# Squares of the prefix passes' norms summed on GpSimd, and GpSimd's weight loads placed along the schedule

## The chip, the cores and the metric

The kernel runs on the 8 cores of one Trainium2 chip, the same program on each, with no exchange between them. The metric is the device time in microseconds (us) of the slowest core, as the median of several runs. PE is TensorE, DVE is VectorE, ACT is ScalarE, POOL is GpSimd, SP is SyncE, which issues DMAs.

## The reference

One layer of a hybrid decoder block on x of 4 x 4096 x 2048 (float32). Cut to what matters:

```
h = rms_norm(x, norm_w)                       # needs the sum of squares over 2048 channels
proj = h @ w_in                               # u, v, z_a | z_b, xBC, dt | gates
y_a = silu(z_a) * u * (tril(W_s) @ layer_norm(v) + b_s)       # in chunks of 128 positions
xbc = silu(causal_depthwise_conv(xBC))        # -> xs, B, C
states = einsum('bclgn,bclgkp->bcgkpn', B, x * decay_to_end)  # one state per chunk
y_b = grouped_rms_norm((scan over chunks of states, B, C + d_skip * xs) * silu(z_b))
x = x + (sum of sigmoid gates * [y_a, y_b] @ w_branch) @ w_out
out = rms_norm(x, final_norm_w)
```

The scan runs over the whole sequence, so a core that computes the second half of a sequence needs the state at its middle.

## The kernel before

Each core takes half of one sequence, 2048 positions, in four main passes of 512 positions (p = 4 to 7). Ahead of them stand four prefix passes (p = 0 to 3) over the first 2048 positions of the sequence, which only build the scan's state; a flag multiplies it by 0 or 1 according to the core's half. x is held with the channels on the partitions, as 16 tiles of 128x512 a pass.

**Order of work.** A planner (plan_prefix, plan_main, plan_norm) gives every unit a beat, one beat being one block of 16 matmuls of 128x512 on PE, and sorts the units; every engine then goes through the same sorted list and takes out its own units, in that order, with semaphore waits between engines. An engine never overtakes: what waits holds up all behind it on that engine.

**A prefix pass** has 24 blocks, eight groups g of x 2g, x 2g+1 and B g, one block a beat (pj, L646). Each block's PSUM bank is evicted by ACT (ev: L874, L875, L878, L883), convolved by DVE with three instructions (tp, L1155: cacc = xpre * w + cacc, both tiles in SBUF, 128x512 float32), and put through SiLU by ACT (si, L939). For each group PE transposes the result (tr, L727, L728; it waits for the SiLU of the group's B), DVE copies it and multiplies it by the decay (tv, L1171, L1172), PE forms the state product (st, L741; it waits for the decayed x), and DVE adds it to the state (hc, L1201, L1205). Early in a pass stand the dt product (da, L692) and a chain of small steps on ACT and DVE (L823, L1078, L838, L844 and others). In its second half DVE also scales the next pass's x (sc, L1043, 16 times).

**The norm.** During pass p - 1 the norm of pass p is made. For each of 16 tiles ACT squares x into one of two bf16 buffers sqp (sq, L808); for p up to 4, PE multiplies the buffer by a matrix of ones (nx, L624), adding over the 16 tiles in bank 5; ACT's square k waits for nx k - 2. Then ACT makes the reciprocal root from the bank (rs, L814 and L816), which the scaling L1043 needs. For p above 4, in the main passes, DVE adds the squares up in float32 instead (na, L1056), splits the sum into two bf16 halves (L1059, L1061), and two matmuls (L618) sum it over the partitions and broadcast it.

**Weights.** A ring of 8 slots holds one block of 128x2048 each, loaded by DMAs that GpSimd issues, 800 in all: load i waits until block i - 8 has been used (L558). After the first loads and the constants GpSimd has nothing else to do until five multiplications of the last output (L595). SP issues the DMAs of x and of the output.

Of the kernel before, what the change touches and what calls it, by code (L numbers as in the profile page):

```python
# [9 lines left out]
ALU = mybir.AluOpType  # L10
# [9 lines left out]
NSLOT = 8  # L20
# [89 lines left out]
def plan_norm(pl, p, t_sq, step_sq, t_sc, step_sc):  # L110
    for k in range(16):
        pl.put(t_sq + k * step_sq, "sq", p, k)
        if p > 4:
            pl.put(t_sq + 0.6 + k * step_sq, "na", "x", p, k)
        if p <= 4 or k == 15:
            pl.put(t_sq + 1.2 + k * step_sq, "nx", p, k)
        pl.put(t_sc + k * step_sc, "sc", p, k)
    pl.put(t_sq + 1.3 + 15 * step_sq, "rs", p)


def plan_main(pl, p):
# [97 lines left out]
def make_schedule():  # L219
    pl = Plan()  # L220
    plan_norm(pl, 0, -20.0, 0.5, -9.0, 0.5)
    pl.put(0.1, "su")
    pl.put(8.6, "k0", 0)
    pl.put(8.7, "k0", 1)
    pl.put(10.0, "kc")
    for p in range(4):
        plan_prefix(pl, p)
    for p in range(4, 8):
        plan_main(pl, p)

    for beat, _, u in sorted(pl.items):
        if u[0] == "sc" and u[1] < 4:
            pl.put(beat + 0.3, "xl", u[1] + 1, u[2])
        if u[0] == "sq" and u[1] > 4:
            pl.put(pass_start(u[1] - 1) + 98.2 + 2 * u[2], "xs", u[1], u[2])
        if u[0] == "ev" and u[2] == "o":
            b, d = pass_start(u[1]), u[3]
            pl.put(b + 130.0 + 4 * d if d < NRS else b + 161.5 + d - NRS, "xr", u[1], d)
    return pl.order(), {u: beat for beat, _, u in pl.items}


# [5 lines left out]
WEIGHTS = []  # L247
# [54 lines left out]
def bank_plan():  # L302
    held, at, free = {}, {}, {}
    for u in SCHED:
        k = u[0]
        if k in ("pj", "ch", "vv", "mx", "k0", "ac", "cb", "yn", "tr", "st"):

            banks = [min((0, 1, 2, 3, 4, 7), key=lambda b: given_back_beat(held[b]) if b in held else -100.0)]
        elif k in ("yf", "yd"):
            banks = [5, 6]  # L310
        elif k == "nf" or k == "nx" and u[2] == (0 if u[1] <= 4 else 15):
            banks = [5]
        elif k == "da":
            banks = [6]
        else:
            continue
        at[u], free[u] = banks[0], []
        for b in banks:
            if b in held and bank_given_back(held[b]) not in free[u]:
                free[u].append(bank_given_back(held[b]))  # L320
            held[b] = u
    return at, free
# [5 lines left out]
class Signals:  # L328
# [18 lines left out]
    def at(self, kind, *key):  # L347
        return self.sem(kind), (self.known[(kind,) + key] if self.known else 1)
# [9 lines left out]
def _build(known):  # L358
# [11 lines left out]
    with ExitStack() as es:  # L370
# [80 lines left out]
        homes.append(xdec[:].rearrange("p c n -> p (c n)").bitcast(F32))  # L451
        residual = [xt[:, i, :] for i in range(NXT)] + [gz[:, 0, :], gz[:, 1, :], gmx[:], cbs[:], e2[:, 1, :]]
        nacc = {"x": e2[:, 0, :], "o": yac[:, 1, :]}
        fsq = [sqp[:, 0, :], sqp[:, 1, :], hb0[:, 0:512], hb0[:, 512:1024]]

        bs_bc = dec[:, 0:2, :].rearrange("p a (g t) -> p (a g) t", g=4)
# [96 lines left out]
        def gpsimd(e):  # L553
            def load(i):
                p, name, n = WEIGHTS[i]
                if i >= NSLOT:
                    e.wait_ge(*at(*weight_given_back(WEIGHTS[i - NSLOT])))
                e.dma_start(out=ring[:, i % NSLOT, :], in_=wn[block_of(name, n)]).then_inc(  # L558
                    *on("w%d" % (i % NSLOT), WEIGHTS[i], by=16))
# [24 lines left out]
            for g in range(8):  # L584
                e.affine_select(out=WgT[:, g, :], in_=WgT[:, g, :], pattern=[[1, 128]], compare_op=ALU.is_ge,
                                fill=0.0, base=0, channel_multiplier=-1).then_inc(*on("const", "WgT", g))
            for i in range(NSLOT, len(WEIGHTS)):
                load(i)

            for d in range(16):  # L590
                if fo_by_pool(7, d):
# [6 lines left out]
        def tensor(e):  # L598
# [11 lines left out]
            for u in SCHED:  # L610
                k = u[0]
                if k == "nx":
                    _, p, kc = u
                    if p > 4:
                        bank(u)
                        e.wait_ge(*at("nh", "x", p))
                        for j in range(2):
                            m = e.matmul(pb(5), lhsT=ones[:], rhs=sqp[:, j, :], start=(j == 0), stop=(j == 1))  # L618
                        m.then_inc(*on("nx", p, kc))
                    else:  # L620
                        if kc == 0:
                            bank(u)
                        e.wait_ge(*at("sqp", p, kc))
                        e.matmul(pb(5), lhsT=ones[:], rhs=sqp[:, kc % 2, :], start=(kc == 0), stop=(kc == 15)).then_inc(  # L624
                            *on("nx", p, kc))
# [168 lines left out]
        def scalar(e):  # L794
            for u in SCHED:
                k = u[0]
                if k == "sq":
                    _, p, kc = u
                    e.wait_ge(*at("xl%d" % u[2], u[1]))
                    if p > 4:  # L800

                        e.wait_ge(*(at("na", "x", p, kc - 2) if kc >= 3 else at("yn", p - 1, 7) if kc else at("yv", p - 1, 7)))
                    elif kc >= 2:
                        e.wait_ge(*at("nx", p, kc - 2))
                    elif p:
                        e.wait_ge(*at("nx", p - 1, 14 + kc))
                    dst = nacc["x"] if p > 4 and kc == 0 else sqp[:, kc % 2, :]
                    e.activation(out=dst, in_=xtile(u), func=AF.Square).then_inc(*on("sqp", p, kc))  # L808
                elif k == "rs":
                    _, p = u  # L810
# [604 lines left out]
```

## Time and profile before

| | us |
|---|---|
| median of 3 runs (3137.24 to 3139.23) | 3137.32 |
| span of the profiled execution, core 2, the slowest | 3157.9 |
| spans of the other cores in it | 3116.1 to 3141.6 |
| PE busy in it | 3012.0 |
| DVE, ACT, GpSimd busy | 1639.9, 1406.1, 441.3 |
| first dt product (da) of pass 1, 2 and 3 | 148.41, 252.03, 355.73 |

Times in the profile are microseconds from the span's start. A row of the order of time gives start, duration, engine, line, operation, output and inputs, how many were merged, and in brackets the idle time of that engine before it and what ended it. Matmuls are pipelined: the distance of their starts tells their cost, not the duration of one. An idle engine matters only where the work it delays sets the end.

### The profile page before, as it was taken

The page shows a single profiled execution, that of the slowest core. Times are in us where ns is not written, and L with a number is a line of the kernel's source. Part 1 is how long each engine was busy: PE and PEld are TensorE (multiplying, and loading weights), DVE is VectorE, ACT ScalarE, POOL GpSimd, SP SyncE. Part 2 cuts the span into 40 slices and gives each one's busy share as a digit, 9 for nine tenths or more (in the row PEclk, how much of TensorE's full clock was granted, in tenths as well). Part 3 has the DMA queues.
Part 4 walks back from the last instruction along what each step waited for, and adds up shares of the span by engine and source line. Part 5 has one row for each costly group of instructions (what it writes and reads, how often), then busy time and mean ns, then how long its engine had stood idle before and what let it go on. Part 6 is the DMA issues. An engine that isn't in the chain of part 4 may idle for free.

```text
span 3157.9 us, 49486 instructions; the slowest of 8 cores (3116.1 to 3157.9 us)
## 1 busy us (share of the span) xinstructions
PE 3012.0 (95%) x15646; PEld 1432.6 (45%) x15950; DVE 1639.9 (52%) x2590; ACT 1406.1 (45%) x2819; POOL 441.3 (14%) x828
## 2 busy tenths in 40 slices
PE   6999999999999989999999989999999899999997
PEld 2444444444444444444444434444444344444443
DVE  3887885666521346766221556764214556662114
ACT  5577655667411136566220356664111455761011
POOL 2111111111111111111111111111111111111111
PEclk9999999999999999999999999999999888999998
DMA  9988976989999989898999978989999877989996
GB/s 198 194 148 158 176 127 128 168 152 158 161 184 182 179 173 173 163 173 153 175 184 169 190 160 165 179 161 155 188 179 182 169 145 140 168 166 148 159 172 150
DMA packets 157836, 524.96 MB, mean 166 GB/s; under 512 B 17680, under 2 KB 17936, under 8 KB 153488
## 3 DMA queue, kind: packets, MB, share of 16 engines
q0 software_dynamic: 115344, 419.61, 79.2%
q1 hardware_dynamic: 42240, 102.17, 11.1%
q8 instruction: 136, 2.23, 0.3%
q14 instruction: 116, 0.95, 0.1%
HBM read 924.24 MB, written 17.04 MB: 298 GB/s over the span
## 4 chain that ended last, share of the span: by engine, by line
PE 61%; DVE 14%; ACT 9%; issue 8%; DMA 7%; SPq 1%; DVEq 1%; ACTq 0%; POOL 0%; POOLq 0%
PE ps L646 55%; DVE sb_cacc L1155 5%; PE ps L664 3%; DMA sb_ring<-wn 2%; DMA out<-sb_yac 2%; DMA sb_ybuf<-x_all 2%; ACT sb_dec L979 2%; ACT sb_e L969 1%; DVE sb_scT L1234 1%; ACT sb_cacc L878 1%; ACT L969 1%; ACT sb_dec L985 1%; DMA sb_dec<-acd 1%; SPq L506 1%; DVE sb_hT L1043 1%
## 5 line engine op out<-in xcount | busy, mean ns | idle before, releaser
L646 PE MATMUL ps<-sb_hT,sb_ring 128*128 128x512 bf16 x7745 | 1770.9, 383 | 26.5 <-ACT sb_gz L890 8.8
L646 PEld LDWEIGHTS ps<-sb_hT,sb_ring 128*128 128x128 bf16 x7936 | 773.3, 98 | 935.9 <-issue 87.8
L558 POOL DMA_DIRECT2D sb_ring<-wn x800 | 425.0, 533 | 2671.3 <-PE ps L646 2276.8
L1155 DVE SCALAR_TENSOR_TENSOR sb_cacc<-sb_xpre,sb_cols,sb_cacc 128x512 f32<-128x512 f32 x672 | 503.0, 750 | 261.0 <-ACT sb_cacc L878 212.5
L646 PE MATMUL ps<-sb_ybuf,sb_ring 128*128 128x512 bf16 x2010 | 450.3, 379 | 2.0
L1132 DVE TENSOR_TENSOR sb_dec<-sb_dec,ps 128x512 f32<-128x512 f32 x128 | 88.0, 687 | 596.9 <-PE ps L646 596.9
L646 PE MATMUL ps<-sb_vm,sb_ring 128*128 128x512 bf16 x1753 | 393.1, 380 | 2.3
L895 ACT ACTIVATE sb_dec<-ps,sb_cols 128x512 f32<-128x512 f32 x128 | 87.9, 687 | 689.1 <-PE ps L646 689.0
L646 PEld LDWEIGHTS ps<-sb_ybuf,sb_ring 128*128 128x128 bf16 x2048 | 200.1, 98 | 241.9
L646 PEld LDWEIGHTS ps<-sb_vm,sb_ring 128*128 128x128 bf16 x1792 | 174.3, 98 | 205.8 <-issue 2.3
L664 PE MATMUL ps<-sb_ring,sb_hT 128*128 128x512 bf16 x996 | 253.4, 407 | 12.0 <-DMA sb_ring<-wn 8.2
L878 ACT ACTIVATE sb_cacc<-ps,sb_cols 128x512 f32<-128x512 f32 x224 | 175.4, 783 | 0.0
L664 PEld LDWEIGHTS ps<-sb_ring,sb_hT 128*128 128x128 bf16 x1024 | 103.6, 103 | 139.1 <-issue 62.3
L979 ACT ACTIVATE sb_dec<-sb_dec,sb_acum 128x128 f32<-128x128 f32 x512 | 163.1, 390 | 1.3
L875 ACT COPY sb_xpre<-ps 128x512 f32<-128x512 f32 x224 | 130.0, 581 | 0.0
L939 ACT ACTIVATE sb_BTg<-sb_cacc 128x512 bf16<-128x512 f32 x64 | 40.3, 629 | 155.8 <-DVE sb_cacc L1155 155.7
L1201 DVE TENSOR_TENSOR sb_H<-sb_H,sb_edec 128x256 f32<-128x256 f32 x160 | 67.0, 419 | 82.0 <-ACT sb_Hbf L957 81.2
L939 ACT ACTIVATE sb_xTg<-sb_cacc 128x512 bf16<-128x512 f32 x128 | 77.9, 628 | 54.0 <-DVE sb_cacc L1155 53.5
L1205 DVE TENSOR_TENSOR sb_H<-sb_H,ps 128x256 f32<-128x256 f32 x160 | 67.3, 421 | 46.4 <-DVE sb_H L1201 24.3
L1273 DVE BATCH_NORM_STATS2 sb_vst<-ps 128x6 f32<-128x512 f32 x64 | 44.6, 698 | 85.3 <-ACT sb_vm L1011 85.3
L957 ACT CAST sb_Hbf<-sb_H 128x256 bf16<-128x256 f32 x128 | 51.0, 399 | 84.7 <-DVE sb_H L1205 84.7
L1172 DVE TENSOR_TENSOR sb_xdec<-ps,sb_w 128x512 bf16<-128x512 bf16 x128 | 87.0, 680 | 0.0
(189 smaller groups left out, 2254.1 us busy)
## 6 DMA issues: line engine op xcount, KB each, us to landing
sb_ring<-wn POOLq DMA_DIRECT2D x800, 512.0 KB, 8.8
sb_dec<-acd SPq DMA_DIRECT2D x32, 1024.0 KB, 10.1
sb_ybuf<-x_all SPq DMA_DIRECT2D x80, 256.0 KB, 15.5
sb_xt<-x_all SPq DMA_DIRECT2D x24, 256.0 KB, 9.2
out<-sb_e SPq DMA_DIRECT2D x24, 256.0 KB, 5.1
out<-sb_yac SPq DMA_DIRECT2D x24, 256.0 KB, 2.6
sb_gz<-x_all SPq DMA_DIRECT2D x16, 256.0 KB, 9.1
sb_cacc<-x_all SPq DMA_DIRECT2D x12, 256.0 KB, 6.8
```

Source lines behind the costliest of these rows:

```text
L558: e.dma_start(out=ring[:, i % NSLOT, :], in_=wn[block_of(name, n)]).then_inc(*on("w%d" % (i % NSLOT), WEIGHTS[i], by=16))
L646: m = e.matmul(pb(b), lhsT=wv[:, kc, :], rhs=rhs[kc], start=(kc == 0), stop=(kc == 15))
L664: m = e.matmul(pb(b), lhsT=hT(p)[:, kc, c * 128:(c + 1) * 128], rhs=wv[:, kk, :], start=(kc == 0), stop=(kc == 15))
L875: e.copy(out=xpre[:, s, 3:515], in_=pb(b)).then_inc(*on("xc", *v))
L878: e.activation(out=cacc[:, m % NCA, :], in_=pb(b), func=AF.Identity, bias=cols[:, C_CB + ci:C_CB + ci + 1], scale=cols[:, C_CW + 96 + ci:C ...
L895: e.activation(out=gat[:, i % 2, h, :], in_=pb(b), func=AF.Sigmoid, bias=cols[:, C_BG + 16 * h + i:C_BG + 16 * h + i + 1], scale=1.0).then ...
L939: e.activation(out=dst, in_=cacc[:, CONV_AT[v] % NCA, :], func=AF.Silu).then_inc(*on("si", *v))
L979: m = e.activation(out=dec[:, hl, cs], in_=dec[:, hl, cs], func=AF.Relu, bias=acum[:, c, 4 * g + hl:4 * g + hl + 1], scale=-1.0)
L1132: e.tensor_tensor(out=gat[:, i % 2, h, :], in0=gat[:, i % 2, h, :], in1=pb(b), op=ALU.mult).then_inc(*on("bm", p, n, i))
L1155: e.scalar_tensor_tensor(out=cacc[:, m % NCA, :], in0=xpre[:, m % NCV, t:t + 512], scalar=cols[:, C_CW + 32 * t + ci:C_CW + 32 * t + ci + ...
L1172: e.tensor_tensor(out=xdec[:, cq, :].rearrange("p c (h n) -> p c h n", h=4), in0=xtk, in1=bc(w2[:, cq, hg], 64), op=ALU.mult).then_inc(*on ...
L1205: e.tensor_tensor(out=H[:, g, :], in0=H[:, g, :], in1=pb(BANK[("st", p, g, c // 2)], c % 2 * 256, c % 2 * 256 + 256), op=ALU.add).then_inc ...
```

## The change

For the norms of passes 1 to 4 the squares no longer go to PE one by one. ACT writes the first square in float32 into a tile that is free in these passes (pacc, the first half of gz), GpSimd adds the 15 others to it (np), copies the sum to bf16 into the first half of sqp, subtracts to get the rest into the second half, and PE sums both over the partitions with two matmuls, as it did for the later norms. The norm of pass 0 stays as it was. The two matmuls and the root stand one beat later than the last nx and the root did.

GpSimd now goes through the sorted list as the other engines do: a unit ld, one beat after the last use of a block, issues the load that takes its slot over. The order of the loads among themselves is the same as before.

```diff
@@ plan_norm
         if p > 4:
             pl.put(t_sq + 0.6 + k * step_sq, "na", "x", p, k)
-        if p <= 4 or k == 15:
-            pl.put(t_sq + 1.2 + k * step_sq, "nx", p, k)
+        elif p:
+            pl.put(t_sq + 0.6 + k * step_sq, "np", p, k)
+        if p == 0 or k == 15:
+            pl.put(t_sq + (2.2 if 0 < p <= 4 else 1.2) + k * step_sq, "nx", p, k)
         pl.put(t_sc + k * step_sc, "sc", p, k)
-    pl.put(t_sq + 1.3 + 15 * step_sq, "rs", p)
+    pl.put(t_sq + (2.3 if 0 < p <= 4 else 1.3) + 15 * step_sq, "rs", p)
@@ make_schedule
+    for beat, _, u in sorted(pl.items):
+        if u[0] == "pj":
+            pl.put(beat + 1.0, "ld", u[1:])
+        elif u[0] == "vv" and u[3] == 3:
+            for q in range(4):
+                pl.put(beat + 1.0, "ld", (u[1], "v", 4 * u[2] + q))
@@ gpsimd
-            for i in range(NSLOT, len(WEIGHTS)):
-                load(i)
+            for u in SCHED:
+                if u[0] == "ld":
+                    if W_AT[u[1]] + NSLOT < len(WEIGHTS):
+                        load(W_AT[u[1]] + NSLOT)
+                elif u[0] == "np":
+                    _, p, k = u
+                    if k:
+                        e.wait_ge(*at("sqp", p, k))
+                        if k > 1:
+                            e.wait_ge(*at("np", p, k - 1))
+                        e.tensor_tensor(out=pacc, in0=pacc, in1=sqp[:, k % 2, :], op=ALU.add).then_inc(*on("np", p, k))
+                    if k == 15:
+                        e.wait_ge(*at("np", p, 15))
+                        e.tensor_copy(out=sqp[:, 0, :], in_=pacc).then_inc(*on("ph0", p))
+                        e.wait_ge(*at("ph0", p))
+                        e.tensor_tensor(out=sqp[:, 1, :], in0=pacc, in1=sqp[:, 0, :], op=ALU.subtract).then_inc(*on("ph", p))
@@ tensor
-                    if p > 4:
+                    if p:
                         bank(u)
-                        e.wait_ge(*at("nh", "x", p))
+                        e.wait_ge(*(at("nh", "x", p) if p > 4 else at("ph", p)))
                         for j in range(2):
                             m = e.matmul(pb(5), lhsT=ones[:], rhs=sqp[:, j, :], start=(j == 0), stop=(j == 1))
@@ scalar
+                    elif p and kc >= 3:
+                        e.wait_ge(*at("np", p, kc - 2))
+                    elif p:
+                        e.wait_ge(*at("nx", p - 1, 15))
                     elif kc >= 2:
                         e.wait_ge(*at("nx", p, kc - 2))
-                    elif p:
-                        e.wait_ge(*at("nx", p - 1, 14 + kc))
-                    dst = nacc["x"] if p > 4 and kc == 0 else sqp[:, kc % 2, :]
+                    dst = sqp[:, kc % 2, :] if p == 0 or kc else nacc["x"] if p > 4 else pacc
```

On GpSimd, the rows before, from the constants on: the loads stand in one run.

```order
L581 MEMSET sb_H 128x2048
L582 MEMSET sb_xdt 128x2048
L585 AFFINE_SELECT sb_WgT<-sb_WgT 128x128 x8
L558 DMA sb_ring<-wn 128x2048 x792
L595 TENSOR_TENSOR sb_cacc<-sb_cacc,sb_yrs 128x512
```

The same engine in the changed kernel, the end of the norm made in pass 0 (L606 is the addition, L567 a load, L609 and L611 the split):

```order
L606 TENSOR_TENSOR sb_gz<-sb_gz,sb_sqp 128x512 x2
L567 DMA sb_ring<-wn 128x2048
L606 TENSOR_TENSOR sb_gz<-sb_gz,sb_sqp 128x512
L567 DMA sb_ring<-wn 128x2048
L606 TENSOR_TENSOR sb_gz<-sb_gz,sb_sqp 128x512
L609 CAST sb_sqp<-sb_gz 128x512
L611 TENSOR_TENSOR sb_sqp<-sb_gz,sb_sqp 128x512
L567 DMA sb_ring<-wn 128x2048 x13
```

Additions now stand between the loads, one or two after each; behind the split 13 loads follow without one, to the next norm.

On ACT, in pass 1, the end of the norm before: an eviction (four rows), a SiLU, the root, the next eviction and a SiLU.

```order
L874 COPY sb_xpre<-sb_halo 128x3
L875 COPY sb_xpre<-ps 128x512
L878 ACTIVATE sb_cacc<-ps,sb_cols 128x512
L883 COPY sb_halo<-sb_xpre 128x3
L939 ACTIVATE sb_xTg<-sb_cacc 128x512
L814 ACTIVATE sb_xrs<-ps 128x512
L816 ACTIVATE sb_xrs<-sb_xrs 128x512
L874 COPY sb_xpre<-sb_halo 128x3
L875 COPY sb_xpre<-ps 128x512
L878 ACTIVATE sb_cacc<-ps,sb_cols 128x512
L883 COPY sb_halo<-sb_xpre 128x3
L939 ACTIVATE sb_BTg<-sb_cacc 128x512
```

The same place in the changed kernel, from the SiLU on (L839 and L841 are the root, L899 to L908 the eviction, L964 the SiLU):

```order
L964 ACTIVATE sb_xTg<-sb_cacc 128x512
L899 COPY sb_xpre<-sb_halo 128x3
L900 COPY sb_xpre<-ps 128x512
L903 ACTIVATE sb_cacc<-ps,sb_cols 128x512
L908 COPY sb_halo<-sb_xpre 128x3
L964 ACTIVATE sb_BTg<-sb_cacc 128x512
L839 ACTIVATE sb_xrs<-ps 128x512
L841 ACTIVATE sb_xrs<-sb_xrs 128x512
```

The root has moved behind the next eviction and the SiLU of a B block.

## Rows read from the trace of the kernel before

**Rows 1.** The page, busy time of each engine, share of the span, instructions.

```profile
PE 3012.0 (95%) x15646; PEld 1432.6 (45%) x15950; DVE 1639.9 (52%) x2590; ACT 1406.1 (45%) x2819; POOL 441.3 (14%) x828
```

**Rows 2.** Stretches: window, length, busy PE, PEld, DVE, ACT, POOL, clock, DMA share, GB/s.

```profile
160.00:205.00 45.00, 43.80 (x248) 21.91 (x254) 35.37 (x64) 35.66 (x80) 5.04 (x10) 0.96 0.74 125
209.00:252.00 43.00, 41.42 (x232) 20.79 (x235) 40.15 (x66) 21.53 (x54) 5.51 (x11) 1.00 1.00 185
```

**Rows 3.** PE's waits from 148.4 to 252 us: total, times, longest.

```profile
PE ps L727 <- ACT sb_BTg L939: 2.4, 1, 2.4
PE ps L741 <- DVE sb_xdec L1172: 1.3, 1, 1.3
PE ps L624 <- ACT sb_sqp L808: 0.4, 1, 0.4
```

**Rows 4.** PE in order of time, pass 1 and the start of pass 2.

```profile
148.41 1.75 PE L692 MATMUL ps<-sb_wdt,sb_vm 128*128 128x32 bf16 x64
...
160.93 0.27 PE L727 MATMUL ps<-sb_ident,sb_xTg 128*128 128x128 bf16 x2 [2.43 <-ACT sb_BTg L939]
...
161.88 5.30 PE L646 MATMUL ps<-sb_vm,sb_ring 128*128 128x512 bf16 x16
...
204.34 0.38 PE L624 MATMUL ps<-sb_sqp,sb_ones 128*128 128x512 bf16 x1
204.56 7.07 PE L646 MATMUL ps<-sb_vm,sb_ring 128*128 128x512 bf16 x31
...
252.03 1.76 PE L692 MATMUL ps<-sb_wdt,sb_hT 128*128 128x32 bf16 x64
```

**Rows 5.** DVE in order of time, pass 1, where it idled for ACT.

```profile
162.65 2.46 DVE L1155 SCALAR_TENSOR_TENSOR sb_cacc<-sb_xpre,sb_cols,sb_cacc 128x512 f32<-128x512 f32 x3 [1.33 <-ACT sb_cacc L878]
...
175.22 2.46 DVE L1155 SCALAR_TENSOR_TENSOR sb_cacc<-sb_xpre,sb_cols,sb_cacc 128x512 f32<-128x512 f32 x3 [0.97 <-ACT sb_cacc L878]
...
181.69 2.46 DVE L1155 SCALAR_TENSOR_TENSOR sb_cacc<-sb_xpre,sb_cols,sb_cacc 128x512 f32<-128x512 f32 x3 [2.29 <-ACT sb_cacc L878]
...
186.01 4.84 DVE L1155 SCALAR_TENSOR_TENSOR sb_cacc<-sb_xpre,sb_cols,sb_cacc 128x512 f32<-128x512 f32 x6 [1.06 <-ACT sb_cacc L878]
...
208.81 2.46 DVE L1155 SCALAR_TENSOR_TENSOR sb_cacc<-sb_xpre,sb_cols,sb_cacc 128x512 f32<-128x512 f32 x3 [3.24 <-ACT sb_cacc L878]
```

**Rows 6.** DVE's groups from 160 to 205 us: busy, mean ns, idle before.

```profile
L1155 DVE SCALAR_TENSOR_TENSOR sb_cacc<-sb_xpre,sb_cols,sb_cacc 128x512 f32<-128x512 f32 x35 | 26.1, 750 | 8.1 <-ACT sb_cacc L878 5.6
...
L1201 DVE TENSOR_TENSOR sb_H<-sb_H,sb_edec 128x256 f32<-128x256 f32 x4 | 1.7, 419 | 0.0
```

**Rows 7.** ACT in order of time, pass 1.

```profile
178.74 1.28 ACT L844 ACT_TABLE_LOAD   x1 [2.50 <-DVE sb_H L1205]
...
204.85 1.28 ACT L814 ACT_TABLE_LOAD   x1 [2.54 <-PE ps L624]
```

**Rows 8.** DVE and POOL in order of time, tail of the kernel.

```profile
3140.95 5.01 DVE L1316 SCALAR_TENSOR_TENSOR sb_cacc<-sb_ybuf,sb_cols,sb_yrs 128x512 f32<-128x512 f32 x3 [3.67 <-ACT sb_yrs L1026]
3140.99 1.26 POOL L595 TENSOR_TENSOR sb_cacc<-sb_cacc,sb_yrs 128x512 f32<-128x512 f32 x1 [31.13 <-ACT sb_yrs L1026]
...
3145.89 3.42 DVE L1316 SCALAR_TENSOR_TENSOR sb_xpre<-sb_ybuf,sb_cols,sb_yrs 128x512 f32<-128x512 f32 x2
3147.05 1.71 POOL L595 TENSOR_TENSOR sb_CTg<-sb_CTg,sb_yrs 128x512 f32<-128x512 f32 x1
...
3149.22 0.74 DVE L1316 SCALAR_TENSOR_TENSOR sb_xTg<-sb_ybuf,sb_cols,sb_yrs 128x512 f32<-128x512 f32 x1
```

**Rows 9.** Pass 0: ACT's wait for x (41 to 103 us), last square, PE behind it.

```profile
ACT sb_sqp L808 <- DMA sb_ybuf<-x_all: 18.7, 11, 3.7
...
98.72 0.63 ACT L808 ACTIVATE sb_sqp<-sb_ybuf 128x512 bf16<-128x512 f32 x1 [2.11 <-DMA sb_ybuf<-x_all]
...
99.72 7.07 PE L646 MATMUL ps<-sb_hT,sb_ring 128*128 128x512 bf16 x31
```

**Rows 10.** The page, DMA issues: count, KB each, us to landing.

```profile
sb_ring<-wn POOLq DMA_DIRECT2D x800, 512.0 KB, 8.8
```

More of the change, by code:

```diff
@@ L310, in bank_plan @@
             banks = [5, 6]
-        elif k == "nf" or k == "nx" and u[2] == (0 if u[1] <= 4 else 15):
+        elif k == "nf" or k == "nx" and u[2] == (0 if u[1] == 0 else 15):
             banks = [5]
@@ L453, in _build @@
         nacc = {"x": e2[:, 0, :], "o": yac[:, 1, :]}
+        pacc = gz[:, 0, :]
         fsq = [sqp[:, 0, :], sqp[:, 1, :], hb0[:, 0:512], hb0[:, 512:1024]]
```

## Prediction

> **What bounds the kernel now.** I read the page first. PE is busy 95% of the span and every other engine about half of it or less [rows 1], so what counts is what holds PE up, and only where the change acts: in the four prefix passes, up to about 459 us. From there on the order of work on every engine is that of before, so a shift gained or lost by then stays to the end. The second view is one whole prefix pass, from one dt product (da) to the next, 148.41 to 252.03 us: 103.6 us [rows 4]. PE's waits in it are short, 2.4 us for the SiLU of a B block, 1.3 us for a decayed x on DVE and 0.4 us for a square [rows 3]. But they stand at the end of the pass and at the start of the next, and the third view, the stretches of a pass, says why: in its second half (209 to 252 us) DVE is busy 40.15 of 43.00 us [rows 2], the rest being gaps between instructions. There DVE is the bound; PE runs ahead of it and meets it in those waits. So a pass ends when DVE's late half ends, and that begins when DVE reaches the convolution at 208.81 us [rows 5]. The question of this change is therefore not PE's matmuls alone, but when DVE enters its late half.
>
> The profiled execution spans 3157.9 us on the slowest core, 0.7% above the median of 3137.3 us of the runs. The page's granted clock is below its usual level only in three slices near the end, far behind the changed passes, so I work out differences inside the prefix passes and add them to the median.
>
> **PE: the matmuls that go.** A norm matmul costs PE 0.22 us (204.34 to 204.56) [rows 4]. Each of four norms goes from 16 to 2: 14 x 0.22 = 3.1 us a pass, 12.3 us in all. The first two of a pass stand before the wait for the B block, which ends at 160.93 us after 2.43 us of idling [rows 4]. ACT and DVE set its end, so these two only lengthen the wait. Twelve remain: 12 x 0.22 = 2.6 us a pass is the most that passes 1 to 3 can gain, 7.8 us.
>
> **GpSimd: the additions that come.** Each norm puts 17 instructions on GpSimd: 15 additions, a cast and a subtraction, all reading SBUF, between about 157 and 205 us of that pass. GpSimd has the time (5.04 us busy of 45.00 [rows 2]). What they do to DVE is shown in one place only, the tail of the kernel, where GpSimd multiplies tiles of the same 128x512 shape beside DVE's scalar_tensor_tensor with two SBUF inputs. While GpSimd works, DVE needs 5.01 us for three and 3.42 us for two, 1.67 to 1.71 us each; once GpSimd has finished, one takes 0.74 us. GpSimd's own go from 1.26 to 1.71 us [rows 8]. So each addition that meets such an instruction delays DVE by 1.67 - 0.74 = 0.93 us. The convolution step L1155 has exactly this form, shape and type.
>
> The Trainium skill (SBUF — State Buffer, Who interferes with whom) says the same as a rule against this change: a DVE instruction with two SBUF inputs contends with a GpSimd instruction that reads SBUF, and the second to issue blocks entirely. The tail rows agree with it. From the per-element figure of the skill (GPSIMD Engine Reference, Elementwise — side-by-side cycle accounting), 512 x 2.6 / 1.2 GHz, my estimate of an undisturbed addition is 1.1 us; with that as the price of a meeting, in place of 0.93, the forecast below would be about 5 us higher.
>
> How many meet? Between 160 and 205 us DVE spends 26.1 us in L1155 and 1.7 us in L1201, both with two SBUF inputs [rows 6]: 27.8 of 45 us, 62%. Of 17 that is 10.5; I take 10, since the first two additions fall where DVE waits for ACT before 162.65 us [rows 5]. So 10 x 0.93 = 9.3 us more for DVE in the first half of each pass. The bounds are 3 and 17 meetings, 2.8 and 15.8 us.
>
> **What DVE can hide.** In the first half DVE idles 1.33, 0.97, 2.29, 1.06 and at last 3.24 us, waiting for ACT [rows 5]. The 1.33 us cannot be filled: ACT comes there straight from the B block that PE waits for as well. Nor can the 2.29 us: the eviction that DVE waits for stands on ACT behind L844, which itself waits 2.50 us for DVE's L1205 [rows 7]; a later DVE makes both later. That leaves 0.97 + 1.06 + 3.24 = 5.3 us. The 3.24 us can be filled because the change moves the reciprocal root (L814, L816) one block later on ACT: before, ACT waited 2.54 us for the last norm matmul and then worked on the root [rows 7], with the next convolution's eviction behind it; now that eviction goes first. The root itself costs ACT what it did; in the full DVE queue the scaling that needs it (L1043) is reached only after the convolution now ahead of it, so I add nothing for the move.
>
> **Sum of a pass, 1 to 3.** DVE enters its late half 9.3 - 5.3 = 4.0 us later than before, and PE's 2.6 us go into longer waits for DVE: the decayed x (L741) and the B block. From there DVE has no idle time to make it good, and the pass ends 4.0 us later. Three passes: +12.0 us.
>
> **Pass 0** is held by something else. ACT waits 18.7 us there for x tiles, and the last square starts only at 98.72 us, when its tile has landed [rows 9]. The PE waits for squares go, but the norm still cannot end earlier. From 99.35 us the last addition, the cast and the subtraction follow one another, at 0.97 (1.67 less DVE's 0.7) to 1.71 us each, 2.9 to 5.1 us; two matmuls more make 102.7 to 104.9 us. Block x9 now runs before them, and the block after it started before at 99.72 + 3.45 = 103.2 us [rows 9]. So -0.5 to +1.7 us; I take 0.
>
> **Weight loads.** The order of the 792 loads is the same; only additions stand between them now, and only in the prefix passes. A load can be held up by two additions, 3.4 us, and by the square they wait for. It lands 8.8 us after its issue [rows 10], and its block is used seven blocks after the one that gave up the slot, 7 x 3.45 = 24 us: some 12 us to spare. No load is among PE's waits of the pass [rows 3]. Cost 0; with the cover gone, each late block would cost PE its lateness.
>
> **TensorE's clock.** After the 2.43 us wait PE's next block takes 5.30 us instead of about 3.6 [rows 4], and the granted clock of that stretch is 0.96 [rows 2]: part of it ran at the lower level, 1.2 instead of 2.4 GHz. Longer waits may bring more such blocks, 1.7 us each, which lie under DVE's path where DVE decides. I leave them to the range.
>
> **Forecast:** 3137.3 + 12.0 = 3149.3 us, slower by 0.4%.
>
> **Rivals.** *First, the gain comes through (faster).* If the additions mostly miss DVE's two-input instructions, at most three meetings a pass, 2.8 us go into the 5.3 us of idle time and PE's 2.6 us stay: 3 x 2.6 = 7.8, 3129.5 us. For it: the additions follow ACT's squares, which are not timed by DVE, and GpSimd has room. Against it: DVE spends 62% of the stretch in the form that the tail shows slowed. *Second, a draw.* With four to seven meetings DVE comes out 4 x 0.93 - 5.3 = -1.6 to 7 x 0.93 - 5.3 = +1.2 us a pass, -5 to +4 us in all, about 3137 us. *Third, all 17 meet (slower still).* 15.8 - 5.3 = 10.5 a pass, 3168.8 us; that needs the convolution to queue without a gap, which a late DVE itself brings nearer. *Fourth, the change doesn't do what it says:* additions wait behind loads, squares behind additions, so the norm would end late and PE would wait for its two matmuls. A pass has about one block (3.45 us) for the last addition, cast and subtraction, 2.9 to 5.1 us of work, so a lateness of up to 1.7 us, 5 us in three passes; it lies inside the cases above. The point between faster and slower is near 5.7 meetings a pass, where 0.93 n = 5.3.
>
> **How the numbers follow.** About 0.2% (6 us) can be told from no change. The forecast, eight to fourteen meetings, has 0.45; still more, 0.08; a draw, 0.25; faster, 0.22. So slower 0.53, same 0.25, faster 0.22. The range goes from the first rival with a little of pass 0's gain, 3128.5 us, to fourteen meetings, 3 x (13.0 - 5.3) = 23 us, 3161 us with pass 0's bound in part. It leaves out some of the first rival and the most of the third.
>
> **What would show it.** Right: in the first half of passes 1 to 3 the mean of L1155's new line rises from 750 ns towards 1000 ns while GpSimd adds, and stays 750 ns in the second half; a pass from da to da takes about 107.6 us instead of 103.6; PE's waits for the decayed x and the B block grow by some 7 us a pass (4.0 us and the 3.1 us of matmuls gone), while those for squares are gone. Wrong: an unchanged mean of L1155, or passes of about 101 us; then the additions do not meet or DVE does not decide. If PE waits for the GpSimd sum at its two matmuls, the fourth rival is at work.

## The result, and the profile after

The changed kernel takes 3158.37 us (median of 6 runs) beside 3138.28 us for the kernel before on the same chip: ratio 1.0055, 95% interval 1.0042 to 1.0068, so 17.3 us slower (13.2 to 21.3). The forecast was +12.0 us, 3149.3 us, in a range of 3128.5 to 3161.0. Executions in which one die ran at a lower granted clock, two of these six among them, are left out of the ratios here and below, which is why the ratio and not the difference of medians is given for every run.

The profiled executions span 3157.9 us (before, core 2) and 3153.6 us (after, core 7). That says nothing of the change: the page of before has three slices with a granted clock of 0.8 near its end, the page of after none. I compare the prefix passes instead, on core 2 of both. The busy line of the page after answers to [rows 1]:

```profile
PE 2991.2 (95%) x15894; PEld 1419.0 (45%) x15894; DVE 1676.3 (53%) x2590; ACT 1406.0 (45%) x2819; POOL 521.8 (17%) x896
```

DVE executes the same 2590 instructions and is busy for 36.4 us more, 9.1 us a prefix pass on average (core 2 there, core 7 here). Its groups in pass 1 of the changed kernel, from 164 to 211 us (GpSimd adding) and from 214 to 261 us (GpSimd only loading), answer to [rows 6]; L1180 is the convolution, before L1155, and L1126 a step on 128x32 whose inputs are both in SBUF, L1101 in the kernel before (last line):

```profile
L1180 DVE SCALAR_TENSOR_TENSOR sb_cacc<-sb_xpre,sb_cols,sb_cacc 128x512 f32<-128x512 f32 x33 | 32.3, 987 | 6.1 <-ACT sb_cacc L903 3.9
L1197 DVE TENSOR_TENSOR sb_xdec<-ps,sb_w 128x512 bf16<-128x512 bf16 x6 | 4.1, 680 | 0.0
L1126 DVE TENSOR_TENSOR sb_aend<-sb_aend 128x32 f32<-128x32 f32 x3 | 1.9, 636 | 0.2
...
L1180 DVE SCALAR_TENSOR_TENSOR sb_cacc<-sb_xpre,sb_cols,sb_cacc 128x512 f32<-128x512 f32 x35 | 26.1, 749 | 2.8 <-ACT sb_cacc L903 0.4
...
L1101 DVE TENSOR_TENSOR sb_aend<-sb_aend 128x32 f32<-128x32 f32 x3 | 0.6, 189 | 0.2
```

The same instruction takes 987 ns on average where GpSimd adds and 749 ns where it doesn't. The product L1197, with one input in PSUM, keeps the 680 ns of before. Single instructions show how it comes about; POOL and DVE, pass 1 after, in order of time (start, duration):

```profile
171.86 1.52 DVE L1126 TENSOR_TENSOR sb_aend<-sb_aend 128x32 f32<-128x32 f32 x1
172.16 1.17 POOL L606 TENSOR_TENSOR sb_gz<-sb_gz,sb_sqp 128x512 f32<-128x512 f32 x1
...
179.54 1.15 POOL L606 TENSOR_TENSOR sb_gz<-sb_gz,sb_sqp 128x512 f32<-128x512 f32 x1 [3.79 <-ACT sb_sqp L833]
179.56 1.68 DVE L1180 SCALAR_TENSOR_TENSOR sb_cacc<-sb_xpre,sb_cols,sb_cacc 128x512 f32<-128x512 f32 x1
...
193.64 0.75 DVE L1180 SCALAR_TENSOR_TENSOR sb_cacc<-sb_xpre,sb_cols,sb_cacc 128x512 f32<-128x512 f32 x1
194.03 1.38 POOL L606 TENSOR_TENSOR sb_gz<-sb_gz,sb_sqp 128x512 f32<-128x512 f32 x1 [0.70 <-ACT sb_sqp L833]
194.50 1.46 DVE L1180 SCALAR_TENSOR_TENSOR sb_cacc<-sb_xpre,sb_cols,sb_cacc 128x512 f32<-128x512 f32 x1
...
201.00 2.02 DVE L1180 SCALAR_TENSOR_TENSOR sb_cacc<-sb_xpre,sb_cols,sb_cacc 128x512 f32<-128x512 f32 x1
201.29 1.17 POOL L606 TENSOR_TENSOR sb_gz<-sb_gz,sb_sqp 128x512 f32<-128x512 f32 x1
```

In the three meetings of 179.54, 194.03 and 201.00 us the convolution ends 0.55 to 0.56 us after the addition does: 179.54 + 1.15 = 180.69 and 179.56 + 1.68 = 181.24; 195.41 and 195.96; 202.46 and 203.02. So it does not run slowly beside GpSimd. It waits until the addition is over and then does its work, 0.2 us shorter than a whole undisturbed one (0.75). A meeting costs the rest of the addition less 0.2 us: here 0.93, 0.71 and 1.27 us. GpSimd itself is rarely held: the median of its 60 additions takes 1148 ns, and 8 take more than 1.25 us, among them the one at 194.03, which started while the convolution of 193.64 was running and took 1.38 us.

Next, whole passes, before (first two rows: passes 1 and 3) and after (last two): window, length, busy PE, PEld, DVE, ACT, POOL, granted clock, DMA share, GB/s.

```profile
148.41:252.03 103.62, 98.90 (x601) 49.72 (x610) 84.12 (x146) 68.13 (x153) 12.66 (x24) 0.98 0.88 160
355.73:457.70 101.97, 97.29 (x600) 49.30 (x609) 84.04 (x146) 67.94 (x154) 12.67 (x24) 1.00 0.85 147
...
152.79:261.23 108.44, 96.19 (x587) 48.10 (x595) 94.34 (x146) 68.00 (x153) 32.35 (x41) 0.98 0.83 158
369.63:478.22 108.59, 96.81 (x587) 47.94 (x595) 94.07 (x146) 68.14 (x154) 32.47 (x41) 0.98 0.73 130
```

DVE's waits for ACT's eviction in the same four passes, in the same order (total us, times, longest):

```profile
DVE sb_cacc L1155 <- ACT sb_cacc L878: 9.6, 6, 3.2
DVE sb_cacc L1155 <- ACT sb_cacc L878: 7.8, 6, 2.3
...
DVE sb_cacc L1180 <- ACT sb_cacc L903: 4.3, 4, 2.3
DVE sb_cacc L1180 <- ACT sb_cacc L903: 4.1, 4, 2.3
```

That closes the account of a pass to within half a microsecond. Pass 1: DVE works 94.34 - 84.12 = 10.2 us more, waits 9.6 - 4.3 = 5.3 us less, 4.9 us in all; the pass is 108.44 - 103.62 = 4.8 us longer. Pass 3: 10.0 us more work, 3.7 us less waiting, 6.3 us; the pass is 6.6 us longer, 0.4 us of it a new wait of the scaling for the root.

PE's waits in pass 1 after answer to [rows 3]:

```profile
PE ps L764 <- DVE sb_xdec L1197: 5.6, 5, 1.3
PE ps L750 <- ACT sb_BTg L964: 4.0, 3, 3.4
PE ps L669 <- ACT sb_cacc L903: 1.8, 1, 1.8
```

11.4 us instead of 4.1: PE has 14 matmuls fewer and loses about what they gave, and the 4.8 us, in waits for DVE and what follows from it.

Over the eight cores, passes 1, 2 and 3 last 103.1, 103.4 and 102.2 us on average before and 108.3, 108.4 and 108.7 after; pass 0 (from the first da to that of pass 1) 110.3 and 111.7. Together +18 us, which is about the slowdown. Nothing behind the prefix passes is needed to explain it.

### The profile page after: what moved, and what is told of

It reads as the page before. It is cut to its first block, busy times and chain, and to the rows that moved or that the text cites. A ratio compares the mean times of both kernels' runs of the same rounds, so it can differ in the third digit from the quotient of the medians.

```text
span 3153.6 us, 49810 instructions; the slowest of 8 cores (3135.1 to 3153.6 us)
## 1 busy us (share of the span) xinstructions
PE 2991.2 (95%) x15894; PEld 1419.0 (45%) x15894; DVE 1676.3 (53%) x2590; ACT 1406.0 (45%) x2819; POOL 521.8 (17%) x896
## 4 chain that ended last, share of the span: by engine, by line
PE 60%; DVE 15%; DMA 11%; issue 7%; ACT 6%; DVEq 1%; SPq 0%; ACTq 0%; POOL 0%; POOLq 0%
PE ps L669 54%; DVE sb_cacc L1180 7%; DMA sb_ring<-wn 5%; PE ps L687 4%; DMA out<-sb_yac 2%; DMA sb_ybuf<-x_all 2%; DMA sb_dec<-acd 2%; DVE sb_xdec L1197 1%; ACT sb_e L994 1%; ACT sb_dec L1004 1%; ACT sb_cacc L903 1%; DVE sb_scT L1259 1%; DVE sb_hT L1068 1%; DVE sb_H L1226 1%; ACT L994 1%
## 5 line engine op out<-in xcount | busy, mean ns | idle before, releaser
L669 PE MATMUL ps<-sb_hT,sb_ring 128*128 128x512 bf16 x7936 | 1774.2, 381 | 18.5 <-ACT sb_gz L915 10.2
L567 POOL DMA_DIRECT2D sb_ring<-wn x800 | 426.5, 534 | 2456.1 <-PE ps L669 2081.3
L1180 DVE SCALAR_TENSOR_TENSOR sb_cacc<-sb_xpre,sb_cols,sb_cacc 128x512 f32<-128x512 f32 x672 | 529.8, 790 | 234.9 <-ACT sb_cacc L903 187.2
L687 PE MATMUL ps<-sb_ring,sb_hT 128*128 128x512 bf16 x1024 | 244.5, 392 | 17.0 <-DMA sb_ring<-wn 15.9
L964 ACT ACTIVATE sb_BTg<-sb_cacc 128x512 bf16<-128x512 f32 x64 | 40.3, 630 | 179.5 <-DVE sb_cacc L1180 179.4
L1226 DVE TENSOR_TENSOR sb_H<-sb_H,sb_edec 128x256 f32<-128x256 f32 x160 | 68.6, 429 | 83.2 <-ACT sb_Hbf L982 82.3
L964 ACT ACTIVATE sb_xTg<-sb_cacc 128x512 bf16<-128x512 f32 x128 | 78.2, 628 | 68.0 <-DVE sb_cacc L1180 67.2
L606 POOL TENSOR_TENSOR sb_gz<-sb_gz,sb_sqp 128x512 f32<-128x512 f32 x60 | 72.9, 1215 | 129.3 <-ACT sb_sqp L833 126.5
L1230 DVE TENSOR_TENSOR sb_H<-sb_H,ps 128x256 f32<-128x256 f32 x160 | 67.4, 421 | 41.6 <-DVE sb_H L1226 24.2
L1197 DVE TENSOR_TENSOR sb_xdec<-ps,sb_w 128x512 bf16<-128x512 bf16 x128 | 87.0, 680 | 0.0
## 6 DMA issues: line engine op xcount, KB each, us to landing
sb_dec<-acd SPq DMA_DIRECT2D x32, 1024.0 KB, 11.5
```

The lines of the kernel that those rows point to most:

```text
L669: m = e.matmul(pb(b), lhsT=wv[:, kc, :], rhs=rhs[kc], start=(kc == 0), stop=(kc == 15))
L687: m = e.matmul(pb(b), lhsT=hT(p)[:, kc, c * 128:(c + 1) * 128], rhs=wv[:, kk, :], start=(kc == 0), stop=(kc == 15))
L964: e.activation(out=dst, in_=cacc[:, CONV_AT[v] % NCA, :], func=AF.Silu).then_inc(*on("si", *v))
L1180: e.scalar_tensor_tensor(out=cacc[:, m % NCA, :], in0=xpre[:, m % NCV, t:t + 512], scalar=cols[:, C_CW + 32 * t + ci:C_CW + 32 * t + ci + ...
L1197: e.tensor_tensor(out=xdec[:, cq, :].rearrange("p c (h n) -> p c h n", h=4), in0=xtk, in1=bc(w2[:, cq, hg], 64), op=ALU.mult).then_inc(*on ...
L1226: e.tensor_tensor(out=Hg, in0=Hg, in1=bc(edec[:, c, 4 * g:4 * g + 4], 64), op=ALU.mult).then_inc(*on("Hm", p, g, c))
```

## The experiments

The theory to test: GpSimd instructions that read SBUF hold up DVE's instructions with two inputs in SBUF, and DVE's lateness, less the idle time it can fill, is the slowdown. Rivals: the other things that the change does, that is the loads' new places, the later root, the sum that arrives late at PE.

### One part alone: the loads, the root, no additions

The loads along the schedule, with nothing else changed:

```diff
-            for i in range(NSLOT, len(WEIGHTS)):
-                load(i)
+            for u in SCHED:
+                if u[0] == "ld":
+                    if W_AT[u[1]] + NSLOT < len(WEIGHTS):
+                        load(W_AT[u[1]] + NSLOT)
```

> The kernel before, with GpSimd going through the schedule for its loads as in the change, and nothing else changed (16 norm matmuls a pass, no additions). Theory (the additions' reads of SBUF delay DVE's two-input instructions): the median of before, within 0.1%, since the order of the loads is the same. Rival (the walk along the schedule itself makes the loads late): some or all of the change's +17 us.

Measured: ratio 1.0014 (0.9995 to 1.0033), passes as before. No effect that can be told.

Only the last nx and the root one beat later:

```diff
-            pl.put(t_sq + 1.2 + k * step_sq, "nx", p, k)
+            pl.put(t_sq + (2.2 if 0 < p <= 4 and k == 15 else 1.2) + k * step_sq, "nx", p, k)
-    pl.put(t_sq + 1.3 + 15 * step_sq, "rs", p)
+    pl.put(t_sq + (2.3 if 0 < p <= 4 else 1.3) + 15 * step_sq, "rs", p)
```

> The kernel before, with only the last norm matmul and the reciprocal root of passes 1 to 4 one beat later, as in the change. Theory: 0 to -6 us, because ACT's next eviction goes ahead of the root and DVE's 3.24 us of idling before its late half shrinks; PE keeps its 16 matmuls. Rival (the later root holds up the scaling of the next pass's x): +3 to +17 us.

Measured: 0.9999 (0.9990 to 1.0008). The move alone neither gains nor costs, but it does two things that cancel. Over the eight cores DVE reaches the first convolution of its late half (the one at 208.81 us in [rows 5]) 56.3 us behind the da instead of 59.5, as the theory has it. But then the scaling waits for the later root, as the rival has it; DVE in pass 1, core 2, a wait that the kernel before does not have:

```profile
DVE sb_hT L1043 <- ACT sb_xrs L816: 2.9, 1, 2.9
```

The changed kernel without additions, cast and subtraction; the norms then sum two of 16 tiles:

```diff
-                elif u[0] == "np":
...
-                        e.wait_ge(*(at("nh", "x", p) if p > 4 else at("ph", p)))
+                        e.wait_ge(*(at("nh", "x", p) if p > 4 else at("sqp", p, 15)))
```

> The changed kernel without GpSimd's additions, cast and subtraction: the two matmuls sum only the last two squares, so 14 of the 16 tiles are left out of the norms of passes 1 to 4. What is left is PE's gain and the later root. Theory: 2.6 us a pass in passes 1 to 3, up to 3 us more where the moved root frees DVE, and 0 to 3 us in pass 0: 3126 to 3131 us, passes of about 101 us. Rival (the change is slow for another reason than the additions): 3145 us or more.

Measured: 0.9983 (0.9973 to 0.9993), -5.3 us: what the removed matmuls, and ACT's waits for them, are worth when GpSimd does nothing for them, a little less than expected. One of its passes (core 2, pass 2, window view), and DVE's wait for the root in pass 1:

```profile
249.61:351.19 101.58, 96.33 (x597) 48.45 (x595) 84.04 (x146) 67.82 (x153) 12.66 (x24) 0.98 0.93 169
...
DVE sb_hT L1054 <- ACT sb_xrs L827: 1.3, 1, 1.3
```

DVE works as long as before (84.04 us), yet the pass is 0.4 to 2.1 us shorter. The root stands where it stood in the run before this one, but DVE waits 1.3 us for it there instead of 2.9. So PE's matmuls did count in the kernel before; there DVE's work does not alone set the end. From this run to the changed kernel it is 5.3 + 17.3 = 22.6 us, the whole price of GpSimd's part.

### The additions alone, and in smaller doses

The kernel before, with all its nx, and GpSimd's 17 instructions (the first line below 15 times) at their places, on scratch tiles that nobody reads; the loads go along the schedule too, here and in the runs with fewer additions, memsets and copies:

```diff
+                        e.tensor_tensor(out=gz[:, 0, :], in0=gz[:, 0, :], in1=gz[:, 1, :], op=ALU.add)
+                        e.tensor_copy(out=gmx[:], in_=gz[:, 0, :])
+                        e.tensor_tensor(out=gmx[:], in0=gz[:, 0, :], in1=gz[:, 1, :], op=ALU.subtract)
```

> The kernel before with its 16 norm matmuls, and GpSimd doing 15 additions, a copy and a subtraction on scratch tiles at the places and behind the waits that the change gives them; their results are used by nothing. So the price of the additions without the gain on PE. Theory: DVE 9 to 10 us a pass more, 2 us of it hidden (the root is not moved), so 7 to 8 us in each of three passes and 0 to 4 us in pass 0: +21 to +28 us, with the mean of DVE's convolution step near 1000 ns while GpSimd adds. Rival (GpSimd's share is only to hold up the loads): slower too, but the convolution step stays at 750 ns and the next run is as slow.

Measured: 1.0049 (1.0036 to 1.0063), +15 us, less than expected, but nearly the whole slowdown from work that no other engine waits for. DVE's groups in its pass 1, 160 to 207 us on core 2 (L1184 is the convolution):

```profile
L1184 DVE SCALAR_TENSOR_TENSOR sb_cacc<-sb_xpre,sb_cols,sb_cacc 128x512 f32<-128x512 f32 x31 | 29.8, 969 | 5.7 <-ACT sb_cacc L905 3.4
L1201 DVE TENSOR_TENSOR sb_xdec<-ps,sb_w 128x512 bf16<-128x512 bf16 x6 | 4.1, 681 | 0.0
L1230 DVE TENSOR_TENSOR sb_H<-sb_H,sb_edec 128x256 f32<-128x256 f32 x3 | 2.3, 774 | 0.0
...
L1234 DVE TENSOR_TENSOR sb_H<-sb_H,ps 128x256 f32<-128x256 f32 x3 | 1.3, 421 | 0.5 <-DVE sb_H L1230 0.5
```

L1230 and L1234 update the same tile with the same shape, one behind the other. The one with both inputs in SBUF goes from 419 to 774 ns, the one that reads PSUM stays at 421. The form of DVE's instruction decides, not the time at which it runs. And L1184's wait for ACT fell from 5.6 us [rows 6] to 3.4 with the root in its old place.

The same with 8 of the 15 additions:

```diff
-                    if k:
+                    if k % 2:
```

> As the run with additions on scratch, with 8 of the 15 additions (those of odd tiles), a copy and a subtraction. Theory (each meeting costs DVE about one addition): somewhat over half of the DVE time of the full set, 5 us a pass less 2 us hidden, +8 to +13 us. Rival (a fixed cost of GpSimd's part, however many additions): as slow as the full set.

Measured: 1.0020 (1.0008 to 1.0032), +6.3 us, a little less than expected; passes of 104.8 to 105.2 us. On core 2 in pass 1 DVE is busy 90.51 us, 6.4 more than before, and waits 4.8 us for evictions, 4.8 less: 1.6 us, against a pass 1.2 us longer than the 103.6 of before.

### What GpSimd must do to hold DVE up

Memsets in place of the 17 instructions: GpSimd writes SBUF and reads nothing.

```diff
-                        e.tensor_tensor(out=gz[:, 0, :], in0=gz[:, 0, :], in1=gz[:, 1, :], op=ALU.add)
+                        e.memset(gz[:], 0.0)
```

> As the run with additions on scratch, but each of GpSimd's 17 instructions a pass only writes (a memset, of 128x1024 float32 where an addition stood, about 0.95 us by the memset of 128x2048 in the trace of before). Same places, same waits, same queue behind them. Theory: no reads of SBUF on GpSimd, so no delay on DVE: within 3 us of before, convolution step at 750 ns. Rival (GpSimd's queue holds up the loads, or writes disturb DVE as well): as slow as the additions, +15 us or more.

This run gave no time that can be compared with before. The same kernel was measured again, with this expectation:

> The kernel before with GpSimd's loads along the schedule and, at the places of the 15 additions, the copy and the subtraction, memsets, which write SBUF and read nothing; PE sums all squares as before. Theory (only what GpSimd reads holds DVE up): the convolution's mean stays 750 ns, a pass 102 to 103.7 us, ratio 1.000 within 0.002. Rival (any GpSimd work in these places, or its place in the order of the loads, costs): a pass over 105 us, +6 us or more.

Measured: 0.9995 (0.9986 to 1.0004). DVE's convolution and GpSimd's memsets in pass 1, core 2:

```profile
L1184 DVE SCALAR_TENSOR_TENSOR sb_cacc<-sb_xpre,sb_cols,sb_cacc 128x512 f32<-128x512 f32 x33 | 24.6, 750 | 7.9 <-ACT sb_cacc L905 5.6
...
L610 POOL MEMSET sb_gz<- 128x1024 f32 x15 | 14.3, 953 | 25.0 <-ACT sb_sqp L835 24.8
```

15 instructions of 953 ns among the convolutions, and these stay at 750 ns. Neither GpSimd's being busy nor its writes cost DVE anything.

Copies, which read one tile and write one:

```diff
-                        e.tensor_tensor(out=gz[:, 0, :], in0=gz[:, 0, :], in1=gz[:, 1, :], op=ALU.add)
+                        e.tensor_copy(out=gz[:, 0, :], in_=gz[:, 1, :])
```

> As the run with additions on scratch, but every addition and the subtraction is a copy that reads one tile and writes another, 0.89 us each by the copy of that run instead of 1.15 to 1.33. Theory (a DVE instruction with two inputs in SBUF waits out any GpSimd instruction that reads SBUF, so the price goes by its length): about 10 of 17 meet, each 0.89 - 0.2 = 0.7 us, 7 us a pass on DVE, of which 3.7 to 5.3 us are filled from its idle time: a pass 104 to 106 us, +6 to +10 us in all; the convolution's mean in the first half about 900 ns. Rival (only GpSimd instructions with two inputs hold DVE up): mean 750 ns, 0 us.

Measured: 1.0002 (0.9992 to 1.0012): no slowdown, where +6 to +10 us were expected. The rows tell why, and that the rival fails as well; the convolution from 160 to 207 us on core 2, then all 60 copies (ns min/median/max):

```profile
L1184 DVE SCALAR_TENSOR_TENSOR sb_cacc<-sb_xpre,sb_cols,sb_cacc 128x512 f32<-128x512 f32 x34 | 27.1, 802 | 8.8 <-ACT sb_cacc L905 6.5
...
L610 POOL COPY sb_gz<-sb_gz x60: 605/617/3486, 42.7 to 405.4; 128x512 f32<-128x512 f32 x60
```

One read is enough: the mean rises to 802 ns, and a single convolution in that stretch takes up to 1086. But these copies take 0.62 us, not the 0.89 that I had taken from the one copy of the other run, so a meeting costs 0.62 - 0.2 = 0.4 us at most. By the pages DVE is busy 11.5 us longer, 2.9 us a pass, and that fits into its idle time.

The Trainium skill (SBUF — State Buffer, Who interferes with whom) says that GpSimd's reads contend with a DVE instruction with two SBUF inputs and its mere writes do not, and that the second to issue blocks. These runs agree on the first two: 750 ns beside memsets, 802 beside copies, 987 beside additions. They agree on the third where the order is plain (an end 0.55 us after the addition's, and the addition of 194.03 us held by a convolution 0.39 us ahead of it), but not at 201.00 us, where the convolution that waited had started first by the trace.

Together the runs make a curve: DVE's added busy time and the added length, both a pass, as means of passes 1 to 3 over the eight cores, and the time of the kernel:

| | DVE, us a pass | pass longer, us | time |
|---|---|---|---|
| memsets | 0.2 | 0.4 | 0.9995 |
| copies | 3.0 | 0.3 | 1.0002 |
| half the additions | 6.4 | 2.2 | 1.0020 |
| all additions on scratch | 11.0 | 5.5 | 1.0049 |

Flat up to about 3 us, then rising: 4.2 of the 6.4 us and 5.5 of the 11.0 us are hidden, near the 3.7 to 5.3 us of idle time that the changed kernel fills in a pass.

### The same sum on DVE

The additions, the cast and the subtraction of the changed kernel moved to DVE's queue, at the same places:

```diff
@@ gpsimd
-                elif u[0] == "np":
...
@@ vector
+                elif k == "np":
...
```

> The changed kernel with the additions, the cast and the subtraction on DVE instead of GpSimd, at the same beats. They cost DVE 15 x 0.69 + 0.43 + 0.69 = 11.5 us a pass, by the rows of the same instructions in the main passes. Theory (DVE sets the pass): 11.5 - 5.3 = 6 us a pass, +18 to +24 us against before, as slow as the change or a little slower: GpSimd takes nothing off DVE. Rival (DVE has room, the slowness comes from GpSimd's own lateness): 3138 us or less.

Measured: 1.0061 (1.0048 to 1.0075), +19 us. The rows of the first half (160 to 207 us, core 2):

```profile
L1180 DVE SCALAR_TENSOR_TENSOR sb_cacc<-sb_xpre,sb_cols,sb_cacc 128x512 f32<-128x512 f32 x33 | 24.7, 750 | 6.2 <-ACT sb_cacc L891 3.9
L1082 DVE TENSOR_TENSOR sb_gz<-sb_gz,sb_sqp 128x512 f32<-128x512 f32 x14 | 9.5, 682 | 0.0
```

DVE needs 682 ns for an addition of its own and lost 0.6 us on average to each of GpSimd's 17 (10.2 / 17). Giving the work to an engine that is 14% busy saved next to nothing.

### Two attempts at a faster kernel

If DVE's late half sets the end, relieving it should help. ACT, idle for half of that time, copies the transposed B of groups 3 to 6 of each prefix pass behind DVE's product; the first attempt places the copy at DVE's own beat and moves the root too:

```diff
-                    e.tensor_copy(out=btok[:, cq, :], in_=trb[:, :, 256:384]).then_inc(*on("bt", p, g, q))
+                    if not bt_by_act(p, g):
+                        e.tensor_copy(out=btok[:, cq, :], in_=trb[:, :, 256:384]).then_inc(*on("bt", p, g, q))
@@ scalar
+                elif k == "tv" and bt_by_act(u[1], u[2]):
+                    e.wait_ge(*at("xe", p, g, q))
+                    e.copy(out=btok[:, 2 * q:2 * q + 2, :], in_=trbank(BANK[("tr", p, g, q)])[:, :, 256:384])
```

> The kernel before with the root one beat later and, in the prefix passes, the copy of the transposed B of groups 3 to 6 on ACT, behind DVE's product, instead of on DVE: 8 x 0.2 = 1.6 us less for DVE in each late half. No additions on GpSimd. If DVE sets the end of a pass, as the theory says, each pass gets 1 to 2 us shorter: 3128 to 3134 us, faster than both kernels. Rival (PE's own matmuls set the pass): 3138 us.

Measured: 1.0104 (1.0090 to 1.0117), +33 us: wrong. The reason stands first among ACT's waits of pass 1:

```profile
ACT sb_btok L959 <- DVE sb_xdec L1187: 27.6, 8, 5.2
```

ACT never overtakes, so 27.6 us of waiting for DVE's products held up the evictions and SiLUs behind them. The second attempt gives the copy a place 0.7 beats later and leaves the root:

```diff
+            if 3 <= g <= 6:
+                pl.put(t + 6.4 + q, "tw", p, g, q)
```

> The kernel before, in which ACT instead of DVE copies the transposed B of groups 3 to 6 of each prefix pass, at a place of its own 0.7 beats behind DVE's product (the root stays in its place). In the run with the copy at DVE's own place ACT waited 27.6 us a pass for DVE's product and held evictions and SiLUs up; here that wait should be nearly gone. Theory (DVE's full late half sets the length of a pass): DVE is relieved of 8 copies of 0.28 us, 2.3 us a pass, so passes 1 to 3 last 100 to 101.5 us instead of 102 to 103.7, 3130 to 3136 us in all. Rival (the wait on ACT or PE's own matmuls set the end): passes stay at 102 or more, 3138 us or slower.

Measured: 0.9998 (0.9986 to 1.0010), no gain; passes of 101.1 to 102.8 us. DVE is busy 82.71 us in pass 2 instead of 84.22, ACT's wait for the products is 6.8 us instead of 27.6, and PE's waits for the B block and for DVE are gone, but a new one has come, 3.5 us in two places, the longer of which is:

```profile
261.13 1.01 PE L751 MATMUL ps<-sb_xdec,sb_btok 128*128 128x256 bf16 x4 [2.77 <-ACT sb_btok L961]
```

So this run does not show that DVE's late half alone sets the end; a wait for ACT's copy took its place. With the run without additions it says that in the kernel before no single engine sets a pass by more than a few us: relief of one brings up a wait for another.

## Why the prediction was right, and where it was off

Direction and mechanism held: slower, because additions hold up DVE's two-input instructions. Step by step:

**What bounds the kernel.** Half right, and the runs show which half. The prediction has a pass end when DVE's late half ends, and that begin with the convolution at 208.81 us in [rows 5]. From the da to this convolution, and from it to the next da, the traces give (us, means of passes 1 to 3 over the eight cores):

| | to the late half | from there | pass |
|---|---|---|---|
| before | 59.5 | 43.3 | 102.9 |
| root one beat later | 56.3 | 46.2 | 102.5 |
| no additions | 56.3 | 45.2 | 101.4 |
| half the additions, scratch | 61.9 | 43.1 | 105.0 |
| all additions, scratch | 65.3 | 43.1 | 108.4 |
| changed kernel | 64.3 | 44.1 | 108.4 |

When DVE enters its late half later than before, the rest takes its 43.1 us and the pass ends as much later: this the prediction had right. When DVE enters it 3.2 us earlier, most of that is lost in the late half, where the scaling waits for the root: there "DVE is the bound" is too strong. In the changed kernel the late half is 0.8 us longer than before; 0.4 us of it is the scaling's wait for the root, the rest stays open.

**PE's matmuls.** At most 2.6 us a pass, 7.8 in three: 5.3 measured without additions, and nothing of it left with them, as the sum had it.

**The price of a meeting.** 0.93 us from the tail [rows 8]; 12 of the 17 instructions meet a two-input one in pass 1 after, by its single instructions, and cost 10.4 us, 0.86 each. The tail gave about the right size for another reason than I took from it: not two instructions slowed side by side, but one that waits.

**The number of meetings.** 10 forecast, 12 found; 9.3 us forecast, 10.2 by the windows. That these are so near is in part luck. The two forms that I counted were met ten times, as forecast, but lost 8.1 us, not 9.3: the convolution 7.7 (62.2 instead of 54.5 us in the pass, last line) and L1226 0.4. The other 2.1 us were lost by L1126 and L1117, small steps of the dt chain that I had left out because they are short; such a step loses as much as a long one (1.33 and 0.78 us):

```profile
L1180 DVE SCALAR_TENSOR_TENSOR sb_cacc<-sb_xpre,sb_cols,sb_cacc 128x512 f32<-128x512 f32 x73 | 62.2, 856 | 9.4 <-ACT sb_cacc L903 4.3
...
L1226 DVE TENSOR_TENSOR sb_H<-sb_H,sb_edec 128x256 f32<-128x256 f32 x8 | 3.7, 467 | 0.0
...
L1126 DVE TENSOR_TENSOR sb_aend<-sb_aend 128x32 f32<-128x32 f32 x3 | 1.9, 636 | 0.2
L1117 DVE TENSOR_TENSOR sb_adt_lo<-sb_adt,sb_adt_hi 128x128 bf16<-128x128 f32 x1 | 1.1, 1068 | 0.1
...
L1155 DVE SCALAR_TENSOR_TENSOR sb_cacc<-sb_xpre,sb_cols,sb_cacc 128x512 f32<-128x512 f32 x73 | 54.5, 749 | 14.8 <-ACT sb_cacc L878 9.6
```

**What DVE can hide.** This is the term that was off. 5.3 us is what passes 1 and 2 of core 2 gave up. But I took pass 1 for all three. It holds the block of 5.30 us at the lower clock [rows 4] and lasts 103.6 us; pass 3 runs at clock 1.00, lasts 102.0 us, and has 1.6 us less idle time on DVE, so only 3.7 us could be filled. Every pass after comes to about 108.5 us, whatever it was before. Over the cores passes 1 to 3 give +16.7 us (5.2, 5.0 and 6.5) where 3 x 4.0 = 12.0 was forecast: in all three DVE has 0.5 to 0.8 us more work than forecast and waits 0.4 us for the root, and in pass 3 it has less idle time to fill. That the 1.33 and the 2.29 us can't be filled was right: the changed kernel's remaining waits include 1.32 and 2.29 us. That the 3.24 us could be filled only because the root moves was wrong: on scratch additions they were filled with the root in its old place.

**The root's move** was put at nothing, since DVE would reach the scaling only after the convolution now ahead of it. In the changed kernel that is nearly so: the scaling waits 0.4 us a pass. Alone it came to nothing for another reason: 3.2 us gained ahead of the late half, 2.9 lost at the scaling.

**Pass 0**: -0.5 to +1.7 forecast, +1.4 on average over the cores, near the upper bound. Its mechanism is the fourth rival's, at this one place: PE waits 2.4 us for the subtraction in pass 0 and nowhere else:

```profile
PE ps L641 <- POOL sb_sqp L611: 2.4, 1, 2.4
```

The size is less sure than the wait: one execution of each kernel is compared, and pass 0 lasts 110.3 us on average in that of before and 108.3 in that with memsets.

**Loads**: 0 forecast, no wait for a load in PE's list of pass 1, and no effect alone.

**The clock**: more blocks at the lower level under DVE's path. All three passes of core 2 after have the granted clock 0.98, pass 3 among them, which had 1.00; they are nevertheless as long as DVE makes them, since on scratch a pass with clock 1.00 (pass 1, core 2) lasts 108.5 us as well:

```profile
149.34:257.87 108.53, 99.23 (x611) 48.94 (x609) 95.54 (x146) 68.02 (x153) 34.80 (x41) 1.00 0.86 157
```

**The rivals.** Twelve meetings a pass are more than the first two rivals allow (three and seven) and fewer than the third's 17. The draw's turning point, 5.7 meetings or 5.3 us of added work a pass, lies where the runs put it, between the copies (3.0 us, no change) and half the additions (6.4 us, +6.3 us); PE kept its matmuls in these two.

## What to carry to other kernels

Before work goes to GpSimd, count the instructions on DVE at that time that read two SBUF tiles, short ones too: each that meets a GpSimd instruction which reads SBUF loses about the rest of that instruction, and the work may be no cheaper than on DVE itself. An idle engine is worth what it doesn't take from the busy one; the idle time that may absorb it is to be read from the shortest pass, not from a typical one. A copy moved to an engine that works in order needs a place behind what it waits for, or it holds up all that follows.

## What was not expected of the hardware

A DVE step on 128x32 that takes 189 ns alone took 1.52 us when it met an addition. The loss doesn't scale with the size of the instruction that is held up, but with what is left of the one that holds it.

A convolution that started 0.29 us ahead of an addition (201.00 and 201.29 us) still waited it out and took 2.02 us, while the one at 193.64 us, 0.39 us ahead, kept its 0.75 us. Over the eight cores of the changed kernel 25 of the 32 convolutions that started 0.20 to 0.35 us ahead of an addition took over 0.9 us, and none of the 58 that started 0.35 to 0.55 us ahead; with additions on scratch 16 of 71 did at 0.35 to 0.40 us. So a start ahead by the trace does not always protect the instruction; what decides stays open.

GpSimd's time for one shape varies with more than its operands. The 15 copies of 128x512 float32 take 0.62 us at the median, the one copy right behind them, of the same form, 0.89 us in each of four passes on core 2, and the next 0.62 us again. What makes the difference stays open.
